# First weight blocks in quarters, z's last row in its own buffer, high parts ahead of the exponentials, three output blocks in h's free columns

**Trace summary.** The page is one execution under the profiler, slowest core; times in us unless marked ns, Lnnn a source line. Parts: engine busy times, 40 slices in busy tenths (PEclk is TensorE's granted clock), DMA queues, the critical chain, the costliest instruction groups (busy, mean ns, idle before and its releaser), DMA issues.

```text
span 991.5 us, 13218 instructions; the slowest of 8 cores (984.4 to 991.5 us)
## 1 busy us (share of the span) xinstructions
PE 959.6 (97%) x5014; PEld 832.5 (84%) x5014; DVE 689.8 (70%) x920; ACT 468.5 (47%) x634; POOL 651.7 (66%) x537
## 2 busy tenths in 40 slices
PE   7999999999999999999989999999999999989997
PEld 6787888788788788999979999999877998767653
DVE  5986999999999999998886111268530075788741
ACT  7565446446446446653684000332230335777632
POOL 1049889889889888986986555279465267767500
PEclk9999999999999999999999999999999999999999
DMA  8303112112112112126675221113132113645391
GB/s 250 117 34 100 43 43 79 43 43 79 42 44 79 43 43 79 58 94 199 192 222 166 70 79 64 44 64 90 47 111 64 64 43 106 177 154 161 107 283 55
DMA packets 32991, 96.04 MB, mean 97 GB/s; under 512 B 3488, under 2 KB 9248, under 8 KB 32928
## 3 DMA queue, kind: packets, MB, share of 16 engines
q1 hardware_dynamic: 29616, 86.74, 28.1%
q10 hardware_dynamic: 3312, 8.46, 2.5%
HBM read 88.89 MB, written 6.29 MB: 96 GB/s over the span
## 4 chain that ended last, share of the span: by engine, by line
PE 51%; DVE 25%; POOL 11%; issue 6%; ACT 3%; DMA 2%; SPq 0%; DVEq 0%; POOLq 0%; ACTq 0%
PE psum L733 36%; DVE psum L1696 15%; PE psum L909 7%; POOL part L635 5%; POOL W_lo L601 3%; PE psum L1039 3%; POOL W_lo L598 2%; PE psum L945 2%; PE psum L754 1%; ACT W_hi L1119 1%; DMA W_raw<-in_w 1%; DVE prob L1880 1%; PE psum L980 1%; DVE R L1613 1%; DMA W<-in_w 1%
## 5 line engine op out<-in xcount | busy, mean ns | idle before, releaser
L733 PE MATMUL psum<-U,W_hi 128*128 128x512 f32 (+1 forms) x1536 | 378.2, 368 | 9.7 <-DVE glu L1675 2.8
L1696 DVE SCALAR_TENSOR_TENSOR psum<-glu,vecs,psum 128x720 f32<-128x720 f32 x351 | 341.4, 973 | 19.6 <-issue 7.5
L733 PEld LDWEIGHTS psum<-U,W_hi 128*128 128x128 f32 x1536 | 276.6, 188 | 54.0 <-issue 4.9
L601 POOL TENSOR_TENSOR W_lo<-W_raw,W_hi 128x256 fp32r<-128x256 f32 x232 | 208.4, 929 | 65.7 <-ACT W_hi L1119 63.3
L635 POOL TENSOR_TENSOR part<-part,prod 128x720 f32<-128x720 f32 x112 | 195.7, 1747 | 61.9 <-ACT prod L1209 50.7
L733 PE MATMUL psum<-U,W_lo 128*128 128x512 f32 (+1 forms) x768 | 219.1, 366 | 0.0
L733 PEld LDWEIGHTS psum<-U,W_lo 128*128 128x128 f32 x768 | 140.7, 188 | 20.2
L598 POOL TENSOR_TENSOR W_lo<-W_raw,W_hi 128x1024 fp32r<-128x1024 f32 x45 | 108.2, 2405 | 56.9 <-ACT W_hi L1119 56.9
L1209 ACT ACTIVATE prod<-glu,vecs 128x720 f32<-128x720 f32 x112 | 97.7, 894 | 44.1 <-POOL part L635 44.0
L733 PE MATMUL psum<-UK,W_hi 128*128 128x352 f32 x480 | 107.5, 324 | 1.4 <-ACT p L1336 0.8
L1119 ACT ACTIVATE W_hi<-W_raw 128x1024 fp32r<-128x1024 f32 x83 | 86.5, 1052 | 7.8 <-PE psum L733 6.0
(11 more groups left out here) (219 smaller groups left out, 1417.3 us busy)
## 6 DMA issues: line engine op xcount, KB each, us to landing
W_raw<-in_w SPq DMA_DIRECT2D x112, 512.0 KB, 4.1
W<-in_w SPq DMA_DIRECT2D x18, 512.0 KB, 6.8
z_dram<-TMP ACTq DMA_DIRECT2D x16, 352.0 KB, 3.1
H<-in_w SPq DMA_DIRECT2D x10, 512.0 KB, 4.7
XF<-in_xT SPq DMA_DIRECT2D x7, 512.0 KB, 11.9
H<-in_xkT SPq DMA_DIRECT2D x8, 352.0 KB, 7.0
H<-z_dram ACTq DMA_DIRECT2D x4, 352.0 KB, 5.4
H<-z_dram SPq DMA_DIRECT2D x4, 352.0 KB, 3.6
```

The source lines that it names most:

```text
L601: last = pool.tensor_tensor(lo_of(n)[:, j, :], raw_of(n)[:, j, :], hi_of(n)[:, j, :].bitcast(F32), ALU.subtract)
L733: last = pe.matmul(acc[:, to:to + n_cols], w[:, n % PARTS, cols], xs, start=start and j == 0, stop=stop and j == 2)
L1696: dve.scalar_tensor_tensor(out=CONV, in0=src, scalar=vec(V_CW + c * TAPS + j), in1=CONV, op0=ALU.mult, op1=ALU.add).then_inc(conv_step, 1)
```

**Old kernel.**

- time, median of 3 runs: 993.15 us (992.98 to 995.08)
- profiled execution: 993.31 us, span of its slowest core 991.5 us
- TensorE (PE) busy: 959.6 us, 97% of the span
- VectorE (DVE) busy: 689.8 us, 70%
- GpSimd (POOL) busy: 651.7 us, 66%
- ScalarE (ACT) busy: 468.5 us, 47%
- chain that ended last, by engine: PE 51%, DVE 25%, POOL 11%
- granted TensorE clock, all cores: 0.997 to 1.000

**Task.**

```python
# layer 0, u = rmsnorm(x)
a, b, z = jnp.split(u @ w_in, 3, axis=-1)
glu = a * jax.nn.sigmoid(b)
y = causal_depthwise_conv(glu, conv_w, width=31)
y = jax.nn.silu(layernorm(y + conv_b, ln_g, ln_b))
h = x + (y * jax.nn.silu(z)) @ w_out
h = h + jax.nn.sigmoid(rmsnorm(h) @ w_ple_gate[0]) * (p[0] @ w_ple_proj[0])
k, v = jnp.split(rmsnorm(h) @ w_kv, 2, axis=-1)      # k: per-head rmsnorm, rotary
# layer 1, u = rmsnorm(h)
q (three groups), gate = split(u @ w_in_b)           # q: per-head rmsnorm, rotary
o = merge of three dilated windowed softmax groups over k, v
h = h + (o * jax.nn.silu(gate)) @ w_out_b
out = h + jax.nn.sigmoid(rmsnorm(h) @ w_ple_gate[1]) * (p[1] @ w_ple_proj[1])
```

**Patch.** The first two blocks are loaded and split in four quarters each, between the rows of x, and TensorE waits for the quarter that it needs; for the first row of x it takes the products with the high part of x first. ScalarE and VectorE take the sixth row of x ahead of its square; there are 15 warming products and not 18. The last row of silu(z) is written to the buffer of the channel sums and not to the one that the other rows share, five copies of the embedding's projection come one step earlier, and the high part of the block that follows the last z block comes later, inside that loop. In the attention the next high parts stand ahead of the wait for the masked scores. The first three output blocks are loaded into columns of h that are free once the queries' rows of it have been transposed, and the later ones are dealt to other slots.

```diff
@@ -82,7 +82,7 @@
-WARM = 18
+WARM = 15
 LEAD = 3
...
@@ -92,7 +92,8 @@
 Z_PLACE = (0, 1, 2, 3, 4, 5, 0, 1, 4, 5, 0, 1, 4, 5, 0, 1)
-FIRST = 2
+QUARTERS = 4
+FIRST_PARTS = 2 * (QUARTERS - 1)
 STAT_BEFORE = 2
...
@@ -168,8 +169,8 @@
 TRAIL_LOW = dict(zip((CENTERED + 3, CENTERED + 6, CT - 2), Z_AFTER))
-PROJ_AT = {6: 0, 7: 1, 8: 3, 9: 5, 10: 7}
-PROJ_NEXT = {7: 2, 8: 4, 9: 6}
+PROJ_AT = {7: 2, 8: 4, 9: 6}
+PROJ_NEXT = {5: 0, 6: 1, 7: 3, 8: 5, 9: 7}
...
@@ -187,6 +188,8 @@
 SLOTS1 = RAWS + 2 * PARTS
+H_W1 = 3
+W1_ORDER = sorted(range(RAWS), key=RAW_LAST.get) + list(range(RAWS, SLOTS1))
...
@@ -425,9 +428,29 @@
                 return head_split, HEAD_LOW.index(n) + 1
-            return w_split, n + 1 - sum(m < n for m in HEAD_LOW)
+            return w_split, FIRST_PARTS + n + 1 - sum(m < n for m in HEAD_LOW)
+
+        def w1_home(n):
+
+            pieces, at, first = ((4, 0, 256), (4, 4, 256), (8, 0, 512))[n]
+            return H[:, at:at + pieces, first:first + S // pieces]
+
+        def w1_half(n, h):
+
+            if n >= H_W1:
+                return W1[:, W1_ORDER[(n - H_W1) % SLOTS1], h * BANK:(h + 1) * BANK]
+            home = w1_home(n)
+            half = home.shape[1] // 2
+            return home[:, h * half:(h + 1) * half, :]
         row_in = [sem(f"row_in{k}") for k in range(KT)]
+
+        def w1_in(n):
+
+            if n >= H_W1:
+                slot = W1_ORDER[(n - H_W1) % SLOTS1]
+                return w1_in_s[slot], ((n - H_W1) // SLOTS1 + 1 + (slot < 2 * QUARTERS)) * 16
+            return row_in[n], 3 * 16
         gain_in, vecs_s, misc_in, consts, zero_set = sem("gain_in"), sem("vecs_s"), sem("misc_in"), sem("consts"), sem("zero_set")
...
@@ -512,6 +535,9 @@
+        def quarter(j):
+            return slice(j * S // QUARTERS, (j + 1) * S // QUARTERS)
+
         block = ctx.enter_context(nc.Block())
...
@@ -519,7 +545,7 @@
                 place, _ = z_place(c)
-                sp.wait_ge(z_stored, (c + 1) * 16)
+                sp.wait_ge(z_stored, (c + 1 if c < CT - 2 else CT) * 16)
                 sp.wait_ge(yz_ready, max(u for u in range(c) if Z_PLACE[u] == place) + 1)
...
@@ -540,12 +566,24 @@
                     sp.dma_start(vecs[:, 0:KT], vecs_in[:, 0:KT]).then_inc(gain_in, 16)
-                if n == 1:
-                    sp.dma_start(XF[:, 1, :], xT[:, 1, :]).then_inc(row_in[1], 16)
+                    for j in range(QUARTERS):
+                        for m in range(2):
+                            sp.dma_start(W_raw[:, m, quarter(j)], w_in[m * P:(m + 1) * P, quarter(j)]).then_inc(
+                                w1_in_s[m * QUARTERS + j], 16)
+                        for k in ((1,), (2, 3), (4, 5), (6, 7))[j]:
+                            sp.dma_start(XF[:, k, :], xT[:, k, :]).then_inc(row_in[k], 16)
+                if n < 2:
+                    continue
                 if n == 2:
-                    for k in range(2, KT):
-                        sp.dma_start(XF[:, k, :], xT[:, k, :]).then_inc(row_in[k], 16)
                     sp.wait_ge(row_in[KT - 3], 16)
+                if n == AT_KQ["q", 6, 0]:
+
+                    sp.wait_ge(u1_ready, KT)
+                    sp.wait_ge(hq_turned, 1)
+                    for i in range(H_W1):
+                        home = w1_home(i)
+                        sp.dma_start(home, w1_dram[i * P:(i + 1) * P, :].rearrange(
+                            "p (a b) -> p a b", a=home.shape[1])).then_inc(row_in[i], 16)
                 slot = RAW_SLOT[n]
...
@@ -574,18 +612,19 @@
                     sp.dma_start(p1[:, :, :], p1T).then_inc(misc_in, 16)
-            for n in range(len(ORDER1)):
-                slot = n % SLOTS1
-                if n < RAWS:
+            for n in range(H_W1, len(ORDER1)):
+                i = n - H_W1
+                slot = W1_ORDER[i % SLOTS1]
+                if i < RAWS:
                     sp.wait_ge(*split_of(RAW_LAST[slot]))
-                elif n < SLOTS1:
+                elif i < SLOTS1:
...
                     sp.wait_ge(w1_used, n - SLOTS1 + 1)
-                sp.dma_start(W1[:, slot, :], w1_in[n * P:(n + 1) * P, :]).then_inc(w1_in_s[slot], 16)
+                sp.dma_start(W1[:, slot, :], w1_dram[n * P:(n + 1) * P, :]).then_inc(w1_in_s[slot], 16)
             for h in range(2):
...
@@ -647,12 +686,15 @@
-            pool.wait_ge(w_split, 1)
-            low(1)
+            for j in range(QUARTERS):
+                pool.wait_ge(w_hi_act, 2 * j + 2)
+                pool.wait_ge(w_split, 2 * j + 1)
+                pool.tensor_tensor(W_lo[:, 1, quarter(j)], W_raw[:, 1, quarter(j)], W_hi[:, 1, quarter(j)].bitcast(F32),
+                                   ALU.subtract).then_inc(w_split, 1)
             for c in range(CT):
...
                 if c == 1:
-                    pool.wait_ge(w_split, max(DVE_LOW) + 1)
+                    pool.wait_ge(*split_of(max(DVE_LOW)))
                 if n not in DVE_LOW:
...
@@ -764,12 +806,25 @@
-            steps = [(n, k) for n in range(2) for k in range(FIRST)]
-            steps += [(n, k) for k in range(FIRST, KT) for n in range(2)]
-            for n, k in steps:
+            def first_parts(n, k):
+                pe.wait_ge(w_split, k // 2 * 2 + n + 1)
+
+            pe.wait_ge(raw_hi, 1)
+            for n in range(2):
+                first_parts(n, 0)
+                for w in (W_hi, W_lo):
+                    for xs, to, n_cols in whole(U_hi[0]):
+                        pe.matmul((RAW_B, RAW_A)[n][:, to:to + n_cols], w[:, n, 0:P], xs, start=w is W_hi, stop=False)
+            pe.wait_ge(raw_lo, 1)
+            for n in range(2):
+                for xs, to, n_cols in whole(U_lo[0]):
+                    last = pe.matmul((RAW_B, RAW_A)[n][:, to:to + n_cols], W_hi[:, n, 0:P], xs, start=False, stop=False)
+            last.then_inc(raw_used, 1)
+
+            for n, k in [(n, k) for k in range(1, KT) for n in range(2)]:
                 pe.wait_ge(raw_lo, k + 1)
-                pe.wait_ge(w_split, n + 1)
-                last = product((RAW_B, RAW_A)[n], n, k, U_hi[k], U_lo[k], whole, k == 0, k == KT - 1)
+                first_parts(n, k)
+                last = product((RAW_B, RAW_A)[n], n, k, U_hi[k], U_lo[k], whole, False, k == KT - 1)
                 if k == KT - 1:
...
@@ -1030,13 +1085,13 @@
             def loaded(n):
-                pe.wait_ge(w1_in_s[n % SLOTS1], (n // SLOTS1 + 1) * 16)
+                pe.wait_ge(*w1_in(n))
...
                 for h in parts:
-                    last = pe.matmul(accs[h], x, W1[:, n % SLOTS1, h * BANK:(h + 1) * BANK], start=start, stop=stop,
+                    last = pe.matmul(accs[h], x, w1_half(n, h), start=start, stop=stop,
                                      skip_group_check=True)
...
@@ -1144,15 +1199,19 @@
+            def first_hi(j):
+
+                for m in range(2):
+                    act.wait_ge(w1_in_s[m * QUARTERS + j], 16)
+                    act.activation(W_hi[:, m, quarter(j)], W_raw[:, m, quarter(j)], ACT.Copy).then_inc(w_hi_act, 1)
+
             act.wait_ge(gain_in, 16)
-            for k in range(KT - 3):
+            for k in range(KT - 2):
                 raw_high(k)
-                if k < 2:
-                    weights_hi(k)
+                if k in (0, 1, 3, 5):
+                    first_hi((k + 1) // 2)
                 raw_square(k)
-            raw_square(KT - 3)
             raw_square(KT - 2)
-            raw_high(KT - 3)
             raw_square(KT - 1)
...
@@ -1226,13 +1285,15 @@
                 act.wait_ge(gemm_done, n + 1)
-                if c:
+                if 0 < c < CT - 1:
                     act.wait_ge(z_stored, c * 16)
+                row = TMP if c < CT - 1 else sum_y
                 tables(SILU)
-                act.activation(halves(TMP[:, :]), halves(acc)[:, :, 0:HK], ACT.Silu).then_inc(z_ready, 1)
-                weights_hi(n + PARTS)
+                act.activation(halves(row[:, :]), halves(acc)[:, :, 0:HK], ACT.Silu).then_inc(z_ready, 1)
+                if c < CT - 1:
+                    weights_hi(n + PARTS)
                 act.wait_ge(z_ready, c + 1)
-                act.dma_start(z_dram[c * P:(c + 1) * P, :], TMP[:, :]).then_inc(z_stored, 16)
+                act.dma_start(z_dram[c * P:(c + 1) * P, :], row[:, :]).then_inc(z_stored, 16)
...
@@ -1354,6 +1415,8 @@
                     ln_silu(c + AHEAD)
+                if c == 6:
+                    weights_hi(Z_LAST[-1] + PARTS)
                 if done in LEAD_AT:
...
@@ -1522,9 +1585,9 @@
                         query(pair + 1)
-                    if s == 0:
-                        query_weights_hi(1, (0,))
+                    query_weights_hi(s + 1, (0,))
                 elif pair + 1 < PAIRS:
+                    query_weights_hi(s + 1, (0,))
                     query_copy(pair + 1)
...
@@ -1534,15 +1597,13 @@
                 if hh:
-                    query_weights_hi(s + 1, (0,))
+                    query_weights_hi(s + 1, (1,))
                 if s:
```

(38 more changed lines are left out.)

**Outcome.** Run time went down by 0.9%.

The kernel now takes 984.55 us (median of 8 runs, 983.8 to 985.37), against 993.26 us (8 runs, 992.49 to 995.08) for the kernel before: ratio 0.991, 95% interval 0.9899 to 0.9921. That is 8.7 us less. The profiled execution took 984.07 us, the span of its slowest core (5) is 982.3 us.

A forecast was written before the change was run, and what follows sets the result against it. The prediction took TensorE, hardly idle between three places where it waits, to bound the kernel: 993.15 - 3.0 - 1.5 - 3.5 - 1.0 = 984.15, called 984.5 us, with 980.5 to 989.5 for 8 in 10.

The forecast's parts named there:

- the three places: Where the change acts, TensorE waits on something else; between them it hardly idles, so time won early should reach the end.
- The start: First blocks in quarters: statistic starts at about 27.3 us, normalised rows at about 35.1; 3.4 us won, 3.0 counted.
- The middle: Two waits for copied projections, 2.6 us, should mostly go with earlier copies and no store wait; 1.5 us counted.
- The attention: Nine TensorE waits for GpSimd's low parts, 7.8 us, shrink as GpSimd starts 1 to 2 us earlier; 3.5 us counted.
- The output blocks: Waits of 1.4 us for the first output blocks go, as those lie early in h's free columns; 1.0 us counted.
- The way to a slower kernel: Attention: high parts delay each of 16 exponentials by 0.96 us, 15.4 us more, about 999.5 us; held unlikely, slower 0.03.

**Why the prediction was right in its total, and where its steps missed.**

The main cause of the gain is that TensorE, which was busy 97% of the span with work that didn't change, waits less in three stages. By kernels that had one part each, the start gave 2.9 us (991.13 against 993.98), the stage around the layer norm 2.6 us (991.38 against 993.98), and the attention's order together with the early output blocks 3.2 us (990.72 against 993.96). The sum, 8.7 us, is what the whole change measured (993.26 to 984.55 us), but not more exactly than to 1 us: by the medians of the undisturbed runs the three give 3.0, 3.2 and 3.5 us, 9.7 in all. The intervals of the single parts are wide (that of the middle reaches no gain), but the traces show each stage shorter. On the slowest cores of the two traces, whose spans differ by 9.2 us, the start is shorter by 1.3 us, the stage around the layer norm by 3.6, the attention up to the last projection of queries by 2.5, and the part from there to the last scores by 1.9.

- **"TensorE hardly idles between the three places, so time won early reaches the end."** Right. What the new start won alone (the norm's first low part at a median of 35.35 us, against 37.1 to 37.6 with the old start) was still there at the layer norm's statistic, 468.4 against 470.1 to 470.55 us. After the last scores both kernels take 32.9 to 33.0 us.

- **The start, 3.0 us, because the norm's statistic starts when the sum of squares is ready, at 27.3 us instead of 30.7.** The size was near the measured 2.9 us, but the step failed twice. First, the prediction read the sum as ready at 26.45 us, the end of the last addition in the chain of waits. That was the sixth of seven. The seventh ran from 27.56 to 28.78 us on the same core, off the chain, because TensorE came to the statistic only later. In the kernel after the sum is ready at 28.78 us on the slowest core, so it did not move. TensorE moved: it came 1.8 us after the sum before, and after the change it waits for it (1.26 us on core 0), with the statistic at 27.8 to 28.8 us. Second, the prediction carried over the 7.79 us from the statistic to the first low part of the norm. On the slowest core they became 8.4 (28.83 to 37.25 us; 7.9 before, read from the same timelines), because VectorE still had low parts of weights to make when the root of the statistic was there, at 33.06 us, and began the norm's first row at 33.57. The norm's first low part came 1.5 to 2 us earlier, not 3.4. The Trainium skill, page "PSUM — Partial Sum Buffer", section "Engine vs sequencer instructions", says that VectorE's queue is strictly first in, first out; the trace agrees, the norm's first row follows the low parts of weights without idle time on all eight cores. The start's other 0.9 us of measured time no trace explains, and its cause stays open.

- **The middle, 1.5 us, from waits for copied projections.** Too small: 2.6 us were measured. The copies, with the later high part, did give the 1.5 us counted: they took the stage around the layer norm from 168.0 us, with the last z row's own buffer alone, to 166.4 to 166.6. The larger piece was not in the row the sum was made from. With the last z row's own buffer alone the kernel took 991.91 us against 993.96. Before, that row was written when the store of the row ahead had landed. On one core that store took 4.67 us and ScalarE idled 2.10 us; on another ScalarE didn't wait at all. The metric is the slowest of eight cores, so a wait that hits some cores counts in full: TensorE was held by it on three of eight, two of these had the longest stages, 169.9 and 170.0 us, and with the buffer alone no core took more than 168.0. The prediction named this wait and gave it no price. The Trainium skill, page "DMA: Bandwidth & Descriptors", section "Latency and other measured facts", gives 0.2 us as HBM's mean access latency and 2 us at high load. From issue to landing z's rows, to and from DRAM, took 2.3 to 6.8 us on core 6 of the kernel before, and no run tells whether load is the cause of that spread.

- **The attention, 3.5 us of the 7.8 us of waits for GpSimd.** Too large as a shortening, and no gain in time when it stood alone (994.07 us against 993.98). The waits for GpSimd's low parts fell by 5.9 us, but waits for VectorE's scaled queries rose from 0.4 to 3.2 us and those for VectorE's low parts from 1.3 to 2.2. What is left is 2.2 us, and the stage from first scores to last projection became 2.5 us shorter. That the gain would partly turn into waits for VectorE was said; it was more than counted.

- **The output blocks, 1.0 us from two waits of 1.4 us.** Right alone, 1.1 us (992.84 against 993.98). What the sum missed is that the two parts aren't independent. The attention's new order alone gained nothing in time: its 2.5 us were lost because the loads of the output blocks waited for VectorE's last low part, which came only 0.85 us earlier where TensorE's last projection ended 2.2 us earlier, and the stage behind grew from at most 17.8 us to as much as 21.1 on one core. With both parts together the kernel took 990.72 us against 993.96. The early output blocks made the attention's gain worth having: the two alone add up to 1.1 us, so 2.1 us of the 3.2 are there only when both are in.

- **The way to a slower kernel, each exponential held back by the high part ahead of it.** It did not happen. In the kernel after, ScalarE's exponentials wait for VectorE's masked scores (13 times and 13.8 us between 835 and 935 us), and no high part waits for its buffer in that stretch.

That the total came out at 984.55 us, for 984.5 predicted, is luck in good part, as errors offset each other: the middle was 1.1 us too small (1.5 for 2.6), the attention with the output 1.3 us too large (4.5 for 3.2), and a start priced by a wrong step measured near its size (3.0 for 2.9).

**What to carry to other kernels.**

A chain of waits shows only the pieces that it runs through. Before you take an event of it as the moment when a producer is done, count the producer's instructions on its own timeline: here the chain had six of seven additions, and the missing one set the new start, 2.3 us later than priced. And when a stage gets shorter, look for the engine that limits it next. Read a stage on all cores, not on the slowest alone: a wait for a DMA that shows on some cores is a full term of a metric that takes the slowest. Before a gain in one stage is added to the sum, look at what the next stage waits for: if its loads hang on an event that doesn't move along, the gain comes back as a wait.

**What was not expected of the hardware.**

- The same store of 352 KB from issue to landing held one core's ScalarE for 2.10 us and another's not at all, in the same execution. Of the three cores on which the last z row waited for it (2.10, 1.64 and 1.14 us), two are the slowest in that stage.
- Between 12 and 16 us TensorE's granted clock fell on three of eight cores in both kernels: to 0.50 (the level of 1.2 GHz) on core 1 of the kernel before, and to 0.68 on the slowest core of the kernel after (a mean of stretches at 1.2 and at 2.4 GHz), where TensorE had sat idle for 2.06 us until 13.03 us. On core 1 of the kernel after it sat idle for 2.01 us until 12.59 us and the clock stayed at 1.00. The stretches of the kernel after, core 5 (length; busy and count of PE, PEld, DVE, ACT, POOL; granted clock, DMA share, GB/s):

```profile
12.00:16.00 4.00, 2.97 (x8) 2.36 (x9) 3.93 (x4) 4.00 (x5) 1.74 (x1) 0.68 1.05 332
16.00:20.00 4.00, 4.00 (x18) 3.23 (x17) 4.00 (x5) 4.00 (x7) 0.91 (x1) 0.89 0.99 313
```

  On that core TensorE was ready for the statistic at 28.54 us, against 26.77 on core 0 (its start less the idle time before it), and waited 0.29 us for the sum instead of 1.26. Part of these 1.8 us is the later x (the second row's low part starts at 11.69 us, against 11.02), and no run tells how much. As the sum was later still, the lower clock cost next to nothing.
- One or two cores of some runs are 2 to 2.5 us shorter in the stage around the layer norm (core 2 before, 165.4 us; core 3 after, 163.8 us), with no wait and no clock that differs. The lead builds evenly from 520 to 635 us, where all products have 352 columns: between 560 and 600 us TensorE starts 255 of them on core 2 of the kernel before and 249 on core 0, at a granted clock of 1.00 on both. The groups of one kind, 520 to 634 us, core 0 and core 2 (count; busy, mean ns of one; idle before):

```profile
L733 PE MATMUL psum<-YR,W_hi 128*128 128x352 f32 x236 | 57.2, 324 | 0.0
...
L733 PE MATMUL psum<-YR,W_hi 128*128 128x352 f32 x240 | 57.4, 320 | 0.0
```

  Core 5 of the kernel before is such a core as well (255 products, 320 ns). It waited 1.64 us for the store and still took only 167.9 us. Why a core is at one pace or the other stays open.
